# Loading each output and feed-forward weight chunk by two transfers of 1024 columns instead of one of 2048

### What does this kernel compute?

```python
D_MODEL = 2048; D_MIX = 2048; D_FF = 5632
mix = jnp.concatenate([out_a, out_b, out_c], axis=-1)
x = x + jnp.einsum('btm,md->btd', mix, w_o)
h2 = rmsnorm(x, norm2_g)
f = jax.nn.silu(jnp.einsum('btd,df->btf', h2, w_ffn_gate)) * jnp.einsum('btd,df->btf', h2, w_ffn_up)
x = x + jnp.einsum('btf,fd->btd', f, w_ffn_down)
y = rmsnorm(x, final_norm_g)
```

### Which lines change?

Each 1 MB chunk of the output and feed-forward weights, except the last one, is loaded by two transfers, of columns 0 to 1023 and of columns 1024 to 2047. Both add 16 to the semaphore of the chunk's buffer, and the count that is waited for grows with them, so a reader still waits for the whole chunk. Chunks of the input projection are loaded as before, and so is the last chunk.

```diff
@@ arrived(i, n): the semaphore and the count that stand for chunk i @@
             if i in (0, LAST):
                 return (first_in if i == 0 else last_in)[n], 16
-            return raw_in[raw_slot(i)], 16 * (uses(raw_slot, i) - (raw_slot(i) == raw_slot(0)))
+            s = raw_slot(i)
+            return raw_in[s], 16 * sum(runs(j) for j in range(1, i + 1) if raw_slot(j) == s)
+
+        def runs(i):
+
+            return 1 if i < N_IN or i == LAST else 2
@@ load(sp, i, halves): behind the waits for the buffer @@
-            for n in halves if i in (0, LAST) else (0,):
-                x = pieces(i)[n] if i in (0, LAST) else slice(0, width(i))
+            for n in halves if i in (0, LAST) else range(runs(i)):
+                half = width(i) // 2 if i in (0, LAST) else width(i) // runs(i)
+                x = slice(half * n, half * n + half)
                 sp.dma_start(raw[raw_slot(i)][:, x], chunk_src(i)[:, x]).then_inc(arrived(i, n)[0], 16)
```

### What does the profiler show before the change?

One profiled execution on the slowest core, in us unless ns is written; L12 is line 12 of the kernel. 1 busy time (PEld: TensorE's weight loads), 2 busy tenths in 40 slices (PEclk: granted clock), 3 DMA queues, 4 the chain that ended last, 5 costly groups with the idle time before them and its releaser, 6 DMA issues.

```text
span 821.9 us, 10225 instructions; the slowest of 8 cores (815.5 to 821.9 us)
## 1 busy us (share of the span) xinstructions
PE 795.9 (97%) x4400; PEld 561.9 (68%) x4400; DVE 485.5 (59%) x388; ACT 422.9 (51%) x367; POOL 31.2 (4%) x49
## 2 busy tenths in 40 slices
PE   5999999999999999999999999999999999999996
PEld 5999989887889878785335666666666665555553
DVE  4763433523433514412166888888888887777776
ACT  5822233414334215432227767777777775666665
POOL 0020000011000010101000000000000000000001
PEclk9999999999999999999999999999999999999998
DMA  8854456364532546979989999999999999999993
GB/s 265 284 163 154 154 167 209 112 238 138 170 142 79 166 153 199 308 232 335 309 293 331 342 345 341 333 336 341 347 330 346 341 338 337 339 340 344 342 320 109
DMA packets 34767, 215.17 MB, mean 262 GB/s; under 512 B 4962, under 2 KB 5012, under 8 KB 15634
## 3 DMA queue, kind: packets, MB, share of 16 engines
q1 hardware_dynamic: 32210, 204.26, 74.9%
q0 software_dynamic: 2224, 9.70, 3.7%
q10 hardware_dynamic: 288, 0.55, 0.3%
HBM read 212.73 MB, written 1.78 MB: 261 GB/s over the span
## 4 chain that ended last, share of the span: by engine, by line
PE 79%; DMA 15%; ACT 3%; DVE 2%; issue 0%; SPq 0%; POOL 0%; DVEq 0%; ACTq 0%
PE psum L614 19%; PE psum L616 18%; PE psum L615 18%; PE psum L688 9%; DMA general<-in_w_up 4%; DMA w_raw_high_place<-in_w_up 4%; DMA pooling_memory<-in_w_up 4%; PE psum L622 4%; PE psum L650 2%; PE psum L629 2%; DVE w_lo_more L587 1%; ACT w_hi_more L582 1%; DMA general<-in_xT 1%; PE psum L857 1%; PE psum L1155 1%; DMA w_raw<-in_w_kc 1%
## 5 line engine op out<-in xcount | busy, mean ns | idle before, releaser
L587 DVE TENSOR_TENSOR w_lo_in<-w_raw,w_hi_in 128x1536 fp32r<-128x1536 f32 (+3 forms) x56 | 92.4, 1660 | 146.9 <-ACT w_hi_in L582 146.7
L614 PE MATMUL psum<-w_hi_in,inputs_split 128*128 128x384 f32 (+4 forms) x432 | 149.4, 346 | 0.0
L582 ACT ACTIVATE w_hi_in<-w_raw 128x1536 fp32r<-128x1536 f32 (+3 forms) x56 | 78.1, 1404 | 134.9 <-PE psum L616 67.8
L615 PE MATMUL psum<-w_hi_in,inputs_split 128*128 128x384 f32 (+4 forms) x432 | 144.4, 334 | 0.0
L616 PE MATMUL psum<-w_lo_in,inputs_split 128*128 128x384 f32 (+4 forms) x432 | 144.4, 335 | 0.0
L614 PEld LDWEIGHTS psum<-w_hi_in,inputs_split 128*128 128x128 f32 (+2 forms) x432 | 76.3, 177 | 21.0 <-issue 18.3
L614 PE MATMUL psum<-w_hi,h_high_part 128*72 128x512 f32 x220 | 87.4, 397 | 1.2 <-DVE w_lo L587 0.9
L616 PE MATMUL psum<-w_lo,h_high_part 128*72 128x512 f32 x220 | 86.6, 394 | 0.0
L615 PE MATMUL psum<-w_hi,h_low_part 128*72 128x512 f32 x220 | 86.4, 393 | 0.0
L615 PEld LDWEIGHTS psum<-w_hi_in,inputs_split 128*128 128x128 f32 (+2 forms) x432 | 76.5, 177 | 3.0 <-issue 0.2
L616 PEld LDWEIGHTS psum<-w_lo_in,inputs_split 128*128 128x128 f32 (+2 forms) x432 | 76.3, 177 | 2.9
(11 more groups left out here) (294 smaller groups left out, 1186.1 us busy)
## 6 DMA issues: line engine op xcount, KB each, us to landing
w_raw<-in_w SPq DMA_DIRECT2D x46, 768.0 KB, 6.1
general<-in_w_gate SPq DMA_DIRECT2D x15, 1024.0 KB, 21.5
general<-in_w_up SPq DMA_DIRECT2D x12, 1024.0 KB, 25.4
general<-in_w_down SPq DMA_DIRECT2D x11, 1024.0 KB, 30.5
w_raw_low_place<-in_w_down SPq DMA_DIRECT2D x9, 1024.0 KB, 33.5
w_raw_high_place<-in_w_up SPq DMA_DIRECT2D x7, 1024.0 KB, 33.4
w_raw_high_place<-in_w_down SPq DMA_DIRECT2D x7, 1024.0 KB, 24.7
w_raw<-in_w_gate SPq DMA_DIRECT2D x6, 1024.0 KB, 27.2
```

Of the source, the lines that this page charges most:

```text
L582: act.activation(w_hi[split_slot(i)][:, x], raw[raw_slot(i)][:, x], ACT.Copy).then_inc(whi_done, 1)
L587: dve.tensor_tensor(w_lo[split_slot(i)][:, x], raw[raw_slot(i)][:, x], w_hi[split_slot(i)][:, x].bitcast(F32), ALU.subtract).then_inc(wlo_ ...
L614: pe.matmul(out, a_hi_, b_hi_, start=first, stop=False, skip_group_check=True)
L615: pe.matmul(out, a_lo_, b_hi_, start=False, stop=False, skip_group_check=True)
```

### What were the times without the change?

| | |
|---|---|
| time, median of 2 runs | 823.87 us (823.32 to 824.42) |
| profiled execution, its own time | 824.03 us |
| its span on the slowest core (core 2) | 821.9 us; the cores' spans are 815.5 to 821.9 us |
| TensorE busy | 795.9 us (97%) |
| VectorE / ScalarE busy | 485.5 us (59%) / 422.9 us (51%) |
| DMA | 215.17 MB in 34767 packets, mean 262 GB/s |
| chain that ended last, by engine | TensorE 79%, DMA 15%, ScalarE 3%, VectorE 2% |
| DMA rate, 500 to 600 us | 340 GB/s |

### What happened to the run time?

Run time went up by 2.3%.

The kernel takes 842.57 us (median of 9 runs) against 823.44 us (8 runs of the kernel before beside them): 1.0229 times as long, 95% interval 1.0214 to 1.0244, or 19 us more. In some runs the cores of one die were granted a lower clock and the kernel took longer; ratios and the times given for experiments leave such runs out, and of the nine here one, of 871.86 us, was of that kind (the other eight have a median of 842.3 us). The profiled execution took 840.79 us, its slowest core 838.7 us (821.9 before).

What follows compares the result with a forecast made beforehand. Weight traffic was taken to bound the kernel, TensorE a hair behind. About 122 chunks after 400 us, each 0.09 us slower from extra packets, gave 823.9 + 11 = 835 us, range 825 to 848.

Steps and rivals of the forecast that it cites:

- what bounds the kernel: From 673.69 us on, weight transfers set the end, TensorE a hair behind; before 667 us prefetched chunks hide the loads' shortfall.
- nothing starts earlier: At the split: both halves raise the same semaphore and it waits for the whole chunk, so no arrival moves.
- issues and the count of transfers do not matter: On the sync queue, issues are not the limit; the doubled small packets were counted among 144 more packets per chunk.
- the price of a packet, 10 ns: On the DMA engines, each extra packet costs about 10 ns: 0.09 us on a chunk's 3.08 us.
- the step from the rate to the end: After 400 us, about 122 chunks each load slower and the delay reaches the end: 11 to 19 us at full effect.
- The term: Packet cost summed over about 122 chunks loaded after 400 us: 11 us added to 823.9 us.
- a reading of the early stretch by rate alone: From 14 to 24 us, counting the 2% idle share as packet time: 0.16 us per chunk, 19 us in all.
- The rival: Eight cores' shared reads, not packets, set 340 GB/s, so time stays at 824 us; within 2% had 0.72, no separate chance.

### Why the kernel became slower, and where the prediction was right and wrong

**The cause.** From about 430 us on the DMA engines have hardly any idle time, and late in the kernel TensorE waits for weights, so a lower load rate reaches the end. Cutting each chunk by columns lowers the rate in two ways:

1. A row of 4 KB in place of 8 KB doubles the packets, and each extra packet takes the engines about 10 ns. From 500 to 600 us the rate fell from 340 to 331 GB/s in the kernel after. With 4 KB rows read from contiguous blocks, one for each half, the kernel took 832.48 us, 1.0113 times the kernel before: this part is 9 us. The Trainium skill, on the page "DMA: Bandwidth & Descriptors", section "Why small descriptors are slow (HBM only)", names a small fixed overhead for each packet; the traces agree that it is about fixed, as from 500 to 600 us rows of 2 KB gave 10.1 ns and rows of 4 KB 9.5 ns for each extra packet.
2. The halves lie in device memory at a pitch (from the start of one row to the next) of 8 KB, 4 KB of each read by one transfer. The same two transfers from contiguous blocks, or from rows at a pitch of 12 KB, give about 1.1% back: 842.57 us with the pitch of 8 KB, 832.48 us with blocks, and 1.011 to 1.012 times the kernel before with 12 KB, measured on another chip, against 1.0229. This part is 10 us. It shows little in the rate (331.5 GB/s with blocks, 329.5 with the pitch of 8 KB, all cores, 440 to 700 us) and more at the end, where the last DMA engine ends 7.1 us behind the mean one instead of 4.6. What in the memory makes the difference was not shown; that one half always falls on every second 4 KB place is an argument only. The Trainium skill, on the same page, section "Latency and other measured facts", tells of copies between tensors in HBM that fell from 207 GB/s at a row pitch of 512 KiB to 103 GB/s at 4 MiB, and of 4 KiB of padding that restored the rate at 4 MiB. Here the pitch is 8 KB and the effect about 1% of the kernel's time, and padding of 4 KB gave it back too.

**Right: what bounds the kernel.** The prediction held that the load rate sets the end and TensorE only just hides it. The waits for transfers in the chain began at 673.69 us before and at 574.46 us after, and TensorE's busy share from 600 to 700 us fell from 99.5% to 89.9%.

**Right: nothing starts earlier.** Both halves raise one semaphore and the reader waits for the whole chunk, so the halves give no earlier split.

**Right: issues and the count of transfers do not matter.** Two transfers for each chunk of whole 8 KB rows took 823.29 us, 0.9998 times the kernel before, though the queue's issues filled 5% of its chain of waits. The small packets behind each transfer were priced like the rest, and rightly: they took 9 ns each in the traces. Their doubling alone lowered the rate from 339.9 to 338.9 GB/s, too little to see in the time.

**Right: the price of a packet, 10 ns.** It had been worked out from a stretch at 14 to 24 us against one at 500 to 600 us, and gave 0.09 us more for each chunk of 3.08 us. Measured: 1.049 MB at 331 GB/s is 3.17 us, 0.09 us more. Part of that agreement is luck, as the measured figure holds some of the pitch's cost: with contiguous blocks a chunk took 0.08 us more, with the pitch of 8 KB 0.10 us more (331.5 and 329.5 GB/s against 339.9, all cores, 440 to 700 us).

**Wrong: the step from the rate to the end.** The prediction multiplied 122 chunks by 0.09 us, got 11 us, and so 835 us, with "within 2%" at 0.72. (The traces have about 129 chunks' worth of weight loads after 400 us, so the count was a little low.) The mean end of the DMA engines did move by just that, from 804.3 to 815.4 us or 11.1 us. But a chunk has landed only when its slowest part has, and at the end of the loads the last engine now ends 7.1 us after the mean instead of 4.1 us. The last chunk landed 14.9 us later, at 820.9 us instead of 806.0. Another 1.4 us stand between its landing and the end, as late chunks come bunched and queue at ScalarE and TensorE: on the slowest core the last piece of the split waited 0.61 us for its transfer before and for none after, and TensorE's last matmul ended 4.5 us after the last landing before and 6.0 us after. That makes 16.3 us in the mean span of the cores of the profiled executions. The median times differ by 19 us; the profiled execution of the kernel after, of 840.79 us, was one of its faster ones. The term was mis-sized, 11 for 19, not misplaced. The prediction had 19 us only as the upper end of its sum, from a reading of the early stretch by rate alone, which was not why it came. So that the measured time lies inside its range is in part luck, and the slowdown of over 2% was the outcome to which it gave 0.27.

**Wrong: one cause where there were two.** The prediction counted packets and did not ask where in memory each half lies. Row length alone costs 9 us, near its 11, and the 10 us of the pitch were nowhere in it. The pitch acts on both the rate and the lag: with contiguous blocks instead, the engines' mean end was 812.9 us and their lag 4.6 us, against 815.4 and 7.1. So 2.5 of the 11.1 us by which the mean end moved came from the pitch.

**The rival fell.** That eight cores' shared reads set the 340 GB/s, whatever the packet, would have left 824 us. Loads of 4 KB and 2 KB rows ran at 331 and 312 GB/s with the same engines busy all the time.

### What carries over to other kernels?

Where the load rate sets the end, cut a chunk by partitions and not by columns: here the first was free, the second cost 2.3%. Halving a transfer pays only if each half has a semaphore that lets work start on it. When pricing a lower rate, add the slowest engine's lag to the mean, and look at what pitch in memory each transfer then reads.

### What did the runs show of the hardware?

- A packet of a weight load cost about 10 ns beside its bytes, from 8 KB down to 2 KB rows (340, 331, 312 GB/s with all 16 engines busy and all 8 cores loading; packets of 383, 197 and 104 ns).
- Two transfers of 64 interleaved partitions loaded at nearly the rate of one of 128: 338.9 and 339.9 GB/s. The small packets behind a transfer took 9 ns each.
- 4 KB rows at a pitch of 8 KB were slower than 4 KB rows without gaps, by about 1.1% of the kernel's time, and the lag of the last engine at the end was 7.1 us against 4.6. A pitch of 12 KB, on another chip, cost about as much as rows without gaps. Why is open.
